# Channel-major inputs in the opening of a two-block model: no transposes, low weights on VectorE

### What does this kernel compute?

```python
h = rms_norm(x, mix_norm_g)                      # x: 512 x 2048
p = h @ w_in                                     # first the LRU branch, then the others
...
hm = rms_norm(mem, mem_norm_g)                   # mem: 256 x 2048
k, v = split(hm @ xa_wkv)                        # xa_wkv: 2048 x 1024
...
kv = rms_norm_2(mem_2, g_mem_2) @ w_mem_kv_2     # the same for the second block
km, vm = split(kv)
```

### What was edited?

The launch passes four more arrays: x and both memories laid out channel-major (`x_ch`, `mem_ch`, `mem_2_ch`), and the parameters as one array with channels on the partitions (`par`). The kernel loads these and makes no transposes in the opening. The token-major x and memories are still loaded, into one buffer one after the other, for the sums of squares alone; those of x come first, those of the memories in the second half, and the roots of the memories are spread at tile 12 of it. `x_spill` is gone, and what was read from it is read from `x_ch`. In the 32 halves of the opening VectorE makes `w_lo`, and GpSimd begins with the first half behind them. TensorE starts a tile when `w_hi` is there and waits for `w_lo` at the third product of the values.

```diff
             def kv_rows(x, kt):
...
-                pe.wait_ge(lo_done, j + 1)
+                wh, wl = [w[:, j % RING, T:2 * T] for w in (w_hi, w_lo)]
+                pe.wait_ge(hi_done, j + 1)
                 pe.wait_ge(mem_ready[x], kt + 1)
...
+                for m, (h, w) in enumerate(((ht_hi, wh), (ht_lo, wh), (ht_hi, wl))):
+                    if m == 2:
+                        pe.wait_ge(lo_done, j + 1)
+                    for blk in range(2):
...
             for kt in range(KT):
                 kv_rows(0, kt)
-                if kt + 4 < KT:
-                    mem_cols(0, kt + 4)
...
-                if kt >= 2:
-                    mem_cols(1, kt - 2 if kt < KT - 1 else KT - 2)
...
                 kv_rows(1, kt)
-                if kt:
-                    x_cols(kt - 1)
-            x_cols(KT - 1)
+                if kt == 12:
+                    pe.wait_ge(v1_kept, 1)
+                    in_rows(0, proj[0])
...
-            with pool.Fori(0, NH // RING) as i:
+            pool.wait_ge(lo_done, 2 * KT)
+            with pool.Fori(2 * KT // RING, NH // RING) as i:
...
+            def w_low(j):
+
+                dve.wait_ge(hi_done, j + 1)
+                dve.tensor_tensor(w_lo[:, j % RING, :], raw[:, j % RING, :], w_hi[:, j % RING, :].bitcast(F32), SUB
+                                  ).then_inc(lo_done, 1)
...
             for k in range(KT):
-                if k + 6 < KT:
-                    mem_low(k + 6)
+                if k + 4 < KT:
+                    mem_low(k + 4)
                 mem_both(k)
...
+                w_low(k + 4)
+                if k == 12:
+                    in_inverted(1, 4)
...
             for k in range(KT):
-                dve.wait_ge(xt_pe, k + 1)
+                if KT + k + 4 < 2 * KT:
+                    w_low(KT + k + 4)
+                dve.wait_ge(xt_in[k // 4], 16)
...
+            def x_tiles(c):
+                sp.wait_ge(mem_ready[c // 2], KT)
+                sp.dma_start(x_t[:, 4 * c:4 * c + 4, :], a["x_ch"][4 * c:4 * c + 4].rearrange("k p t -> p k t")
+                             ).then_inc(xt_in[c], 16)
...
-                act.dma_start(n_x[u][:], x_spill[u]).then_inc(tile_in[u], 16)
+                act.dma_start(n_x[u][:], a["x_ch"][u]).then_inc(tile_in[u], 16)
...
+    tiles = {"x_ch": inputs["x"], "mem_ch": inputs["mem"], "mem_2_ch": inputs["mem_2"]}
+    laid = {name: x[0].T.reshape(KT, P, x.shape[1]) for name, x in tiles.items()}
+    laid["par"] = _np.concatenate([inputs[source].reshape(n, P).T for _, n, source in PARAMS], axis=1)
```

The order of the loads in SP's queue, a load of the ring waiting until `w_lo` of the slot's last use is made:

```diff
+            for t in range(4):
+                kv_rows(4 + 2 * t)
+                x_rows(t)
+                kv_rows(5 + 2 * t)
+                mem_tiles(1, 4 * t, 4 * t + 4)
+            for j in (12, 13, 14):
                 kv_rows(j)
+            mem_rows(0)
+            for j in (15, 16):
                 kv_rows(j)
+            mem_rows(1)
...
+            for j in (17, 18):
+                kv_rows(j)
+            x_tiles(0)
```

More of the change, by code:

```diff
@@ L60 @@
 PARAM = {}
[L61 to L66, removed]
+PARAMS = [("mix_norm_g", 16, "mix_norm_g"), ("xa_norm_g", 16, "xa_norm_g"), ("mem_norm_g", 16, "mem_norm_g"),
+          ("final_norm_g", 16, "final_norm_g"), ("g_pre", 16, "g_pre_2"), ("g_post", 16, "g_post_2"),
+          ("g_mem", 16, "g_mem_2"), ("lru_conv_w", 16, "lru_conv_w"), ("lru_conv_b", 4, "lru_conv_b"),
+          ("lru_ba", 4, "lru_ba"), ("lru_bx", 4, "lru_bx"), ("lru_lambda", 4, "lru_lambda"),
+          ("ml_conv_w", 24, "ml_conv_w"), ("ml_conv_b", 6, "ml_conv_b"), ("ml_norm_g", 6, "ml_norm_g"),
+          ("pool_scale", 8, "pool_scale_2"), ("b_alpha", 4, "b_alpha_2"), ("g_gla", 8, "g_gla_2"),
+          ("b_merge", 64, "b_merge_2")]
 _c = 0
[L68 to L71, removed]
+for _name, _n, _source in PARAMS:
+    PARAM[_name] = _c
+    _c += _n
 NPARAM = _c
@@ L80 @@
 SWA_SETS = ((0, 384), (384, 896), (896, 1408), (1408, 1920))
-X_LOADS = (2, 4, 5, 6)
-IN_SQUARES = {1: 0, 2: 1, 5: 4, 6: 2, 7: 3, 8: 5, 9: 6, 10: 7}
+X_SQUARES = {4: 0, 6: 1, 8: 2, 10: 3}
+MEM_SQUARES = {2: 0, 3: 1, 6: 2, 7: 3}
 WARM = 20
@@ L211, in build @@
         dve_phase, act_phase = sem("dve_phase"), sem("act_phase")
-        norms_in, params_in, consts_built = sem("norms_in"), sem("params_in"), sem("consts_built")
-        mem_in = [[sem(f"mem{x}_in{c}") for c in range(4)] for x in range(2)]
+        par_in, consts_built = sem("par_in"), sem("consts_built")
+        memt_in = [[sem(f"memt{x}_in{c}") for c in range(4)] for x in range(2)]
+        mem_in, xt_in = [sem(f"mem_in{t}") for t in range(4)], [sem(f"xt_in{c}") for c in range(4)]
         x_in, weights_in = [sem(f"x_in{t}") for t in range(NT)], sem("weights_in")
-        spilled, out_done = sem("spilled"), sem("out_done")
+        out_done = sem("out_done")
         tile_in = [sem("tile_in0"), sem("tile_in1")]
@@ L219, in events @@
             return Events(sem(name), names)
-        x_spill = nc.dram_tensor("x_spill", (KT, P, T), F32, kind="Internal").ap()
         x3_spill = nc.dram_tensor("x3_spill", (T, D), F32, kind="Internal").ap()
@@ L228, in build @@
         pro = Region((m_at, m_end))
-        mem_tok = pro("mem_tok", [P, 4, D])
+        mem_ch = pro("mem_ch", [P, 2, KT, M])
         x_t = at("x_t", [P, KT, T], m_at)
-        stack = [pro(f"stack{i}", [P, P]) for i in range(3)]
         lru_wa, lru_wx = pro("lru_wa", [P, 4, P]), pro("lru_wx", [P, 4, P])
-        x_tok = at("x_tok", [P, NT, D], xy_at)
+        tok = at("tok", [P, NT, D], xy_at)
         r_in = small[:, 32:40]
@@ L236, in build @@
         mlg_raw, mlg_w = pro("mlg_raw", [P, KT, 8]), pro("mlg_w", [P, KT * 16 + 112], F32R)
-        unread = at("unread", [P, D], kv1_at)
         r_diag = at("r_diag", [P, 8, P], kv2_at)
@@ L368, in build @@
         norm_sq, norm_acc = sem("norm_sq"), sem("norm_acc")
-        par_pe, par_dve = sem("par_pe"), sem("par_dve")
-        mem_t = [sem("mem_t0"), sem("mem_t1")]
+        v1_kept = sem("v1_kept")
         mem_hi, mem_ready = sem("mem_hi"), [sem("mem_ready0"), sem("mem_ready1")]
@@ L373, in build @@
         r_x_kept, k1_kept = sem("in_x_kept"), sem("k1_kept")
-        xt_pe, xt_x = sem("xt_pe"), sem("xt_x")
         lru_pe, lru_act, lru_dve = events("lru_pe", "gates"), events("lru_act", "z i t root"), \
@@ L423, in build @@
         x3_in, x3_scaled, g_row_in = sem("x3_in"), sem("x3_scaled"), sem("g_row_in")
-        NPAR_DMA = sum(len(x) for x in STACKS[1:]) + 2
         CONSTS = 7 + len(MO_SLOPES) + len(SWA_SLOPES)
@@ L427, in build @@
         VB = [[TB[0], TB[1], proj[0], proj[1]], S]
-        MEM_V, MEM_K, X_BANK = [proj, S[0:2]], [TB, S[2:4]], [proj[0], proj[1], TB[0], TB[1]]
+        MEM_V, MEM_K = [proj, S[0:2]], [TB, S[2:4]]
         OUT_PARTS = [(t, c, c + n) for t, n in enumerate((1024, 1024, 1024, T)) for c in range(0, D, n)]
@@ L441, in gla_kv @@
             return bank[:, x * GLA_DV:(x + 1) * GLA_DV]
[L443 to L461, removed]
         block = ctx.enter_context(nc.Block())
@@ L485, in _, with mem_tiles, x_rows, mem_rows @@
             wkv = [a["xa_wkv"][0], a["w_mem_kv_2"][0]]
[L487 to L490, removed]
+            def mem_tiles(x, k0, k1):
+                src = a["mem_2_ch" if x else "mem_ch"][k0:k1].rearrange("k p t -> p k t")
+                sp.dma_start(mem_ch[:, x, k0:k1, :], src).then_inc(memt_in[x][(k1 - 1) // 4], 16)
+            def x_rows(t):
+                sp.dma_start(tok[:, t, :], a["x"][0][t * P:(t + 1) * P, :]).then_inc(x_in[t], 16)
+            def mem_rows(t):
+                sp.wait_ge(in_ss, t + 1)
+                sp.dma_start(tok[:, t, :], a["mem_2" if t // 2 else "mem"][0][t % 2 * P:(t % 2 + 1) * P, :]
+                             ).then_inc(mem_in[t], 16)
+            def x_tiles(c):
+                sp.wait_ge(mem_ready[c // 2], KT)
+                sp.dma_start(x_t[:, 4 * c:4 * c + 4, :], a["x_ch"][4 * c:4 * c + 4].rearrange("k p t -> p k t")
+                             ).then_inc(xt_in[c], 16)
             def kv_rows(j):
@@ L496, in _ @@
             kv_rows(0)
[L497 to L503, removed]
+            mem_tiles(0, 0, 4)
+            kv_rows(1)
+            kv_rows(2)
+            mem_tiles(0, 4, 8)
+            kv_rows(3)
+            mem_tiles(0, 8, 12)
+            mem_tiles(0, 12, 16)
+            for t in range(4):
[4 more added lines that the diff above has]
+            for j in (12, 13, 14):
                 kv_rows(j)
-            mem_rows(1, 1)
-            for j in range(6, 8):
+            mem_rows(0)
+            for j in (15, 16):
                 kv_rows(j)
[L508 to L519, removed]
+            mem_rows(1)
             sp.dma_start(mlg_raw[:], w1[:, C_ML_I:C_ML_I + 8].rearrange("(k p) n -> p k n", p=P)).then_inc(mlg_in, 16)
@@ L522, in _ @@
             sp.dma_start(lru_wx[:], a["lru_wx"][0].rearrange("g i o -> i g o")).then_inc(weights_in, 16)
-            for j in range(KT, 2 * KT):
+            for j in (17, 18):
+                kv_rows(j)
```

(224 more changed lines are left out.)

### What does the profiler show before the change?

The page is one execution under the profiler, slowest core; times in us unless marked ns, Lnnn a source line. Parts: engine busy times, 40 slices in busy tenths (PEclk is TensorE's granted clock), DMA queues, the critical chain, the costliest instruction groups (busy, mean ns, idle before and its releaser), DMA issues.

```text
span 3297.7 us, 39101 instructions
## 1 busy us (share of the span) xinstructions
PE 3279.6 (99%) x14939; PEld 2684.5 (81%) x14939; DVE 760.7 (23%) x1220; ACT 1078.7 (33%) x1652; POOL 1380.1 (42%) x593
## 2 busy tenths in 40 slices
PE   9999999999999999999999999999999999999999
PEld 8877788887888877788888888888888887788887
DVE  3563321013124433300021101111111134200201
ACT  6542323333246434322223323333222222222332
POOL 7542324434443433344443444344444434444443
PEclk9999999999999999999999999999999999999999
DMA  7522323333432422233333333233333333333342
GB/s 283 173 77 71 83 64 83 86 86 100 120 119 91 128 72 76 77 102 96 96 90 84 95 89 85 81 90 94 98 96 95 95 96 90 102 96 96 100 160 98
DMA packets 536105, 330.88 MB, mean 100 GB/s; under 512 B 16940, under 2 KB 510900, under 8 KB 534708
## 3 DMA queue, kind: packets, MB, share of 16 engines
q1 hardware_dynamic: 522228, 304.82, 32.7%
q10 hardware_dynamic: 13760, 24.39, 2.2%
HBM read 316.58 MB, written 12.58 MB: 100 GB/s over the span
## 4 chain that ended last, share of the span: by engine, by line
PE 66%; issue 23%; POOL 10%; ACT 0%; POOLq 0%; DVE 0%; ACTq 0%; DVEq 0%
PE proj L682 55%; POOL w_lo L661 10%; PE s L1472 3%; PE proj L1472 1%; PE t L1472 1%; PE s L1167 1%; PE t L707 1%; PE t L1167 1%; PE proj L1167 0%; PE s L1458 0%; PE s L1369 0%; PE t L682 0%; PE s L1251 0%; PE t L828 0%; PE s L1333 0%
## 5 line engine op out<-in xcount | busy, mean ns | idle before, releaser
L661 POOL TENSOR_TENSOR w_lo<-raw,w_hi 128x1024 fp32r<-128x1024 f32 x564 | 1378.0, 2454 | 1891.7 <-ACT w_hi L1511 1865.2
L682 PE MATMUL proj<-ht_hi,w_hi 128*128 128x512 f32 x3424 | 1359.5, 397 | 2.9 <-DVE ht_lo L2795 1.0
L682 PE MATMUL proj<-ht_hi,w_lo 128*128 128x512 f32 x3424 | 1334.5, 390 | 0.0
L682 PE MATMUL proj<-ht_lo,w_hi 128*128 128x512 f32 x3424 | 1333.2, 389 | 0.0
L1511 ACT ACTIVATE w_hi<-raw 128x1024 fp32r<-128x1024 f32 x528 | 543.7, 1054 | 878.0 <-PE proj L682 713.7
L682 PEld LDWEIGHTS proj<-ht_hi,w_hi 128*128 128x128 f32 x3424 | 643.1, 188 | 150.7 <-issue 17.8
L682 PEld LDWEIGHTS proj<-ht_lo,w_hi 128*128 128x128 f32 x3424 | 643.5, 188 | 135.8 <-issue 6.7
L682 PEld LDWEIGHTS proj<-ht_hi,w_lo 128*128 128x128 f32 x3424 | 642.8, 188 | 135.7
L682 PE MATMUL proj<-yh,w_lo 128*128 128x512 f32 x368 | 143.2, 389 | 0.0
L682 PE MATMUL proj<-yl,w_hi 128*128 128x512 f32 x368 | 143.2, 389 | 0.0
L682 PE MATMUL proj<-yh,w_hi 128*128 128x512 f32 x368 | 143.2, 389 | 0.0
(11 more groups left out here) (557 smaller groups left out, 2853.0 us busy)
## 6 DMA issues: line engine op xcount, KB each, us to landing
raw<-in_w_in_dram SPq DMA_DIRECT2D x404, 512.0 KB, 3.8
raw<-in_w_out_dram SPq DMA_DIRECT2D x64, 512.0 KB, 3.9
raw<-in_xa_wkv_dram SPq DMA_DIRECT2D x16, 512.0 KB, 6.8
raw<-in_w_mem_kv_dram SPq DMA_DIRECT2D x16, 512.0 KB, 3.4
raw<-in_w_br_gla_dram SPq DMA_DIRECT2D x16, 512.0 KB, 3.9
raw<-in_w_br_pool_dram SPq DMA_DIRECT2D x16, 512.0 KB, 3.9
mem_tok<-in_mem_dram SPq DMA_DIRECT2D x8, 512.0 KB, 7.4
x_tok<-in_x_dram ACTq DMA_DIRECT2D x4, 1024.0 KB, 7.9
```

The lines of the kernel that those rows point to most:

```text
L661: pool.tensor_tensor(w_lo[:, slot, :], raw[:, slot, :], w_hi[:, slot, :].bitcast(F32), ALU.subtract).then_inc(lo_done, 1)
L682: ins = pe.matmul(dst, w, x[:, kt, c0:c1], start=first and n == 0 and m == 0, stop=last and n == len(kts) - 1 and m == 2)
```

### How fast was the old version?

| what | value |
|---|---|
| time, median of 3 runs | 3297.4 us (3296.67 to 3299.45) |
| profiled execution, span | 3297.7 us |
| TensorE busy | 3279.6 us (99%), 14939 matmuls |
| GpSimd busy | 1380.1 us (42%) |
| ScalarE busy | 1078.7 us (33%) |
| VectorE busy | 760.7 us (23%) |
| chain that ended last | PE 66%, issue 23%, POOL 10% |
| DMA in the first of 40 slices | 283 GB/s |
| HBM read, written | 316.58 MB, 12.58 MB |

### Did it help?

The edit hardly moved the run time (+0.48%).

The changed kernel takes 3313.97 us (median of 4 runs, 3312.99 to 3314.53) against 3297.64 us before: a ratio of 1.0048, 95% interval 1.0036 to 1.0059. It is 16.3 us slower, where 11 us of gain were forecast.

What follows compares the result with a forecast made beforehand. TensorE, busy 99% of the span, bounds the kernel, so time follows the LRU's start: 118.20 us before, 104 by the opening's terms (14 us sooner), taken as 107; 11 us gained gives 3286.5 us, range 3281 to 3294.

Steps and rivals of the forecast that it cites:

- each engine's sum per tile: Low-half tiles of the opening: VectorE's operations total 2.75 to 2.85 us per tile, beside TensorE's 2.82, with VectorE trailing at first.
- The matmuls and the transposes: Opening, 32 channel tiles: 3.17 us each with transposes, 2.82 us of matmuls without, so 90 us of matmuls remain.
- The start: First tile of the opening, at 10.70 us before: claimed to begin about 1.5 us sooner.
- the slow beginning: First tiles of the opening: claimed to lose some 2.5 us.
- The hold at tile 12: Opening, rows that end in the value copies of tile 12: may hold TensorE for about 3 us.
- The loads: Opening: memories and x come twice, without the spill, some 34 MB; 88 us at 387 GB/s, close under the matmuls.
- the 280 GB/s: Opening's load queue starves the tiles: 34 MB take 121 us, LRU starts near 128, kernel 3307 us; slower had chance 0.06.

### Why was the prediction wrong?

**The main cause** is the order of two engines' programs in the second half of the opening, for the second memory. VectorE makes the low half of weights ahead of `x_n`; ScalarE's copy of `x_n` stands ahead of the high half that the next low half needs. So the two wait for each other in a ring, w_hi 1.04, w_lo 1.22, x_n 0.74, copy 0.63 us and their overlaps and signals, 3.54 us per tile and 5.4 us in the four tiles with a square of 1.9 us on ScalarE, against 2.82 us of matmuls. TensorE had a lead of some tiles and then followed the ring: from 93.52 us on its tiles started 3.19, 3.53, 5.43 and 5.43 us apart, and at tile 12 it stood for 8.2. The half took 63.0 us, 52.1 before. With `x_n` put ahead of the low half, and nothing else changed, it took 46.1 us and the kernel 3296.53 us instead of 3313.97: 17.4 us, more than the whole loss of 16.3.

**The step that failed** was to set each engine's sum per tile, 2.75 to 2.85 us on VectorE, beside TensorE's 2.82 and to take the greatest: the waits between VectorE and ScalarE were put at nothing. As a sum it was generous: 1.22 us for a low half, 0.74 for x_n, 0.68 for the low part of x, 2.64 us. But a sum says how fast an engine could be if nothing came late, and the round took 3.54 us. I did not follow one tile through both programs and ask what each instruction stands behind.

**The matmuls and the transposes** were sized rightly. Without transposes, and with the ring open, 16 tiles took 46.1 us, 2.88 each with the spread of the roots, against 52.1 us before. The start came 2.7 us sooner, where 1.5 were counted; at the slow beginning, put at 2.5 us, TensorE stood 0.8 and 3.0 us for VectorE.

**The hold at tile 12** of the second half, where TensorE spreads the roots of the memories behind the copy of the values, was put at 3 us and measured 8.2. It was a follower of the ring: with `x_n` ahead of the low half TensorE did not stand there.

**The loads** are the second step that failed: 34 MB for the whole opening were held to fit under the matmuls at 387 GB/s. The rate was there, 399 GB/s from 20 to 40 us and 372 over the first half, so the 280 GB/s that I named as the way to a slower kernel did not happen; that its 3307 us lie nearer to the outcome than the forecast is luck, as most of the loss came from the ring. But the bytes are not spread evenly. By the two windows, 372 GB/s over 62.9 us and 182 over 63.0, some 23.4 MB moved in the first half, a part of them already for the second, and 11.5 in the second; at 387 GB/s I estimate 60 us for the 23.4, against 45 us of matmuls in 16 tiles of 2.82. The order counts too, as an average does not say when a given half of the weights arrives. The first half took 62.8 us, 55.4 before, with the queue's share at 1.01.

Two parts of that were shown, both on top of the reordered kernel, at 3296.53 us. With the gate weights and LRU weights moved behind the weights that were needed soon, it took 3290.64 us and the first half 57.0; in the changed kernel one issue of 6.25 us had put the second of the second memory's 16 halves of weights (half 17) off to 54.06 us, and TensorE stood 6.9 us at the roots of x, which ScalarE makes behind that half. With seven eighths of the token-major x and memories not loaded at all (the sums of squares then rest on 256 channels), it took 3286.43 us and the first half 51.4. So the doubled bytes cost the first half about 11 us, some of them shared with the 6 us of the small loads; how they add up is open. The measured time is 27.5 us above the forecast of 3286.5: the order of the two instructions is worth 17.4 of them, and the bytes left out the other 10.1. With both, the LRU started at 105.50 us, where 107 was forecast.

**VectorE or GpSimd for the low halves** was not a free choice either. With GpSimd making them again, and the rest of the change kept, the kernel took 3302.38 us: the ring was gone, but operations of VectorE with both inputs in SBUF rose from 0.75 to as much as 2.71 us beside GpSimd, and the second half took 52.7 us. The Trainium skill, SBUF — State Buffer, section "Who interferes with whom", says that a VectorE instruction with two SBUF inputs contends with a GpSimd instruction that reads SBUF, and its section "Summary: rules for kernel authors" that the one issued second blocks until the first is done; this trace agrees, 2.71 us for an `x_n` that began at 87.77, beside a GpSimd operation of 2.7 us that had begun at 87.48. Before the change, x_n read PSUM and took 0.75 us. The low part of x had both inputs in SBUF then too, and took 0.68 us where it began first, at 86.25 to GpSimd's 86.34; there GpSimd's operation took 2.85 us. In the changed kernel a GpSimd operation that began first, at 137.68, took 2.40 us, and the `x_n` of 137.70 took 2.92. No run put x_n's input back into PSUM, so the reason for the 2.71 us rests on these rows.

### What carries over to other kernels?

When work moves to another engine, write the two in-order programs side by side and follow one tile through them: an instruction costs what it stands behind, and a ring of two engines that are busy for 62% and 53% of the time (38.8 and 33.2 of 63.0 us) can be slower than the engine that was thought to bound. Put what another engine waits for ahead of what is only needed four tiles later. In a full queue, look at what stands in front of the load that is needed next, and sum the bytes by stage and not over the whole opening.

### What was not expected of the hardware?

TensorE pays for a stand twice. The granted clock was 0.50 from 62.5 to 68.4 us, after the stand of 6.94 us, which is the 1.2 GHz level, and then full. The timeline of TensorE in the changed kernel shows the stand's end and the step:

```profile
62.49 2.08 PE L737 MATMUL s<-r_diag,ones 128*128 128x128 f32 x8 [6.94 <-ACT r_diag L1505]
...
67.78 0.41 PE L728 MATMUL t<-ht_lo,w_hi 128*128 128x256 f32 x1
67.99 0.41 PE L728 MATMUL t<-ht_hi,w_lo 128*128 128x256 f32 x1
...
68.41 0.28 PE L728 MATMUL t<-ht_lo,w_hi 128*128 128x256 f32 x1
68.53 0.28 PE L728 MATMUL t<-ht_hi,w_lo 128*128 128x256 f32 x1
```

The starts are 0.21 us apart, then 0.12: half of those 5.9 us, about 3 us, is lost on top of the stand itself. The second long stand, 8.16 us at tile 12, was followed by a granted clock of 0.55 from 122.67 to 126.80 us. In the second half of the reordered kernel, where TensorE never stood, the clock was 1.00 throughout.

Behind a load of 64 KB in runs of 32 bytes the next issue took 6.25 us, where the issue of a load of 512 KB takes 0.33 us in most rows. With the three small loads moved to where the queue was less full, the same issue took 1.64 us, so the filling of the queue has a part; how much is due to the small runs was not tried apart.
